# A bidirectional recurrence cut into 512, 512, 512, 511 and 2 tokens in place of five pieces of 410, with earlier positions and longer gating operations

## The diff under test

The own chunk's windows become 512, 512, 512, 511 and 2 tokens. The first slot's positions are loaded ahead of the weights, and VectorE makes their angles, and ScalarE their sines and the first block's squares, before the input weights are scaled. The gate branch's weights are loaded in two halves behind the others and scaled by ScalarE in iterations 1 and 3 in place of once at the start. The two copies that set up the shared key's table for each block go from VectorE to GpSimd. In the 12 windows of the other chunks two VectorE operations of the gating take two and four channel tiles at once in place of one.

```diff
-        wsz = [(CH + 1) // nwo + (1 if i < (CH + 1) % nwo else 0) for i in range(nwo)]
+        wsz = [512] * (nwo - 2) + [511, 2]
...
+        def g_step(w):
+            return 2 if wins[w][0] == "slot" else 1
+        def b_step(w):
+            return 4 if wins[w][0] == "slot" else 1
+        def g_of(w, ct):
+            return ct - ct % g_step(w)
+        def b_of(w, ct):
+            return ct - ct % b_step(w)
...
             sp.dma_start(out=PP, in_=pp_d).then_inc(pp_in.s, pp_in.tick16("pp"))
+            sp.dma_start(out=RP0.bitcast(I32), in_=posk[0]).then_inc(pos_in[0].s, pos_in[0].tick16("k", 0))
...
-            sp.dma_start(out=STGY3, in_=w_in[:, 512:1280].rearrange("(k p) c -> p k c", p=128)).then_inc(wy_in.s, wy_in.tick16("w"))
-            for s in range(4):
-                if s >= 1:
-                    sp.wait_ge(rope.s, rope.at("cast", s - 1))
+            sp.wait_ge(wx.s, wx.at("all"))
+            sp.wait_ge(wx2.s, wx2.at("all"))
+            for half in range(2):
+                if half:
+                    sp.wait_ge(wy.s, wy.at(0))
+                sp.dma_start(out=STGY3, in_=w_in[half * 512:half * 512 + 512, 512:1280].rearrange("(k p) c -> p k c", p=128)).then_inc(
+                    wy_in.s, wy_in.tick16(half))
+            for s in range(1, 4):
+                sp.wait_ge(rope.s, rope.at("cast", s - 1))
                 sp.dma_start(out=RP0.bitcast(I32), in_=posk[s]).then_inc(pos_in[0].s, pos_in[0].tick16("k", s))
...
+                k = i + 3                                   # GpSimd's loop
+                if 0 <= k < K1:
+                    j = k % NB
+                    if 0 <= w < NL:
+                        pool.wait_ge(xcb.s, xcb.at(w, 3))
+                    pool.wait_ge(rtab.s, rtab.at("gainc", k // NB))
+                    if k >= 1:
+                        pool.wait_ge(kr_e.s, kr_e.at(k - 1))
+                    pool.tensor_copy(out=TABK[64:96], in_=FC[32 * j:32 * j + 32, 0:512]).then_inc(ktab.s, ktab.tick(k, "c"))
+                    pool.wait_ge(ktab.s, ktab.at(k, "c"))
+                    pool.tensor_copy(out=TABK[96:128], in_=FS[32 * j:32 * j + 32, 0:512]).then_inc(ktab.s, ktab.tick(k, "s"))
...
             act.wait_ge(lp.s, lp.at("all"))
+            sines(0)
+            squares_of(0)
             act.wait_ge(wx_in.s, wx_in.at(1))
...
-                if i == -2:
-                    act.wait_ge(wy_in.s, wy_in.at("w"))
-                    for kc in range(8):
-                        ins = act.activation(out=WY3[:, kc, :], in_=STGY3[:, kc, :], func=AF.Copy, scale=ppc("gat", kc))
-                    ins.then_inc(wy.s, wy.tick("all"))
+                if i in (1, 3):
+                    half = i // 2
+                    act.wait_ge(wy_in.s, wy_in.at(half))
+                    for kc in range(4):
+                        ins = act.activation(out=WY3[:, 4 * half + kc, :], in_=STGY3[:, kc, :], func=AF.Copy, scale=ppc("gat", 4 * half + kc))
+                    ins.then_inc(wy.s, wy.tick(half))
...
+            dve.wait_ge(pos_in[0].s, pos_in[0].at("k", 0))
+            slot_angles(dve, 0)
             dve.wait_ge(wx_in.s, wx_in.at(1))
...
-                    dve.tensor_copy(out=TABK[64:96], in_=FC[32 * j:32 * j + 32, 0:512]).then_inc(krt.s, krt.tick(k))
-                    dve.tensor_copy(out=TABK[96:128], in_=FS[32 * j:32 * j + 32, 0:512]).then_inc(rtab.s, rtab.tick(k, "tab"))
-                    dve.wait_ge(rtab.s, rtab.at(k, "tab"))
+                    dve.wait_ge(ktab.s, ktab.at(k, "s"))
...
-                    for ct in range(4):
-                        dve.wait_ge(g_t.s, g_t.at(i, ct, 1))
-                        dve.scalar_tensor_tensor(out=TI3[:, ct, 0:n], in0=TI3[:, ct, 0:n], scalar=1.0, in1=XC3[:, ct, 0:n], op0=ALU.add,
+                    for ct in range(0, 4, g_step(i)):
+                        c = slice(ct, ct + g_step(i))
+                        dve.wait_ge(g_t.s, g_t.at(i, c.stop - 1, 1))
+                        dve.scalar_tensor_tensor(out=TI3[:, c, 0:n], in0=TI3[:, c, 0:n], scalar=1.0, in1=XC3[:, c, 0:n], op0=ALU.add,
                                                  op1=ALU.mult).then_inc(g_i.s, g_i.tick(i, ct))
...
+                    for ct in range(0, 4, b_step(i)):
+                        c = slice(ct, ct + b_step(i))
+                        dve.wait_ge(g_i.s, g_i.at(i, g_of(i, c.stop - 1)))
+                        dve.wait_ge(g_s.s, g_s.at(i, c.stop - 1))
+                        dve.tensor_tensor(out=TI3[:, c, 0:n], in0=TI3[:, c, 0:n], in1=A23[:, c, 0:n], op=ALU.mult).then_inc(g_b.s, g_b.tick(i, ct))
```

More of the change, by code:

```diff
@@ L216, in _write @@
         CQ3 = [f32(2 * 512).rearrange("p (c t) -> p c t", c=2) for _ in range(2)]
-        LRB = f32(-(-(CH + 1) // -(-(CH + 1) // 512)))
+        LRB = f32(512)
         regs[:] = [[pass1_end, ASZ]]
@@ L240, in _write @@
         STGX3 = arena[:, xro_o:xro_o + 8 * 672].rearrange("p (k c) -> p k c", k=8)
-        STGY3 = arena[:, lru_o:lru_o + 8 * 768].rearrange("p (k c) -> p k c", k=8)
+        STGY3 = arena[:, xro_o + 4608:xro_o + 4608 + 4 * 768].rearrange("p (k c) -> p k c", k=4)
         regs[:] = [[keep_end, ASZ]]
@@ L347, in _write @@
         pos_in = [sig("pos_in%d" % i) for i in range(1)]
-        p_mm, p_out, p_act, stash, q_tab = (sig(n) for n in ("p_mm", "p_out", "p_act", "stash", "q_tab"))
+        p_mm, p_out, p_act, stash, q_tab, ktab = (sig(n) for n in ("p_mm", "p_out", "p_act", "stash", "q_tab", "ktab"))
         wg_in = [sig("wg_in%d" % i) for i in range(2)]
@@ L817, in pool_stage_a @@
                     kind, kw, t0, _ = wins[w]
-                    if w == 0:
-                        pool.wait_ge(wy.s, wy.at("all"))
                     if kind == "slot":
@@ L828, in pool_stage_a @@
                         if i >= 0:
-                            pool.wait_ge(g_i.s, g_i.at(i, ct))
+                            pool.wait_ge(g_i.s, g_i.at(i, g_of(i, ct)))
                         pool.tensor_scalar(out=XC3[:, ct, 0:n], in0=tap_src(w, ct, 3), scalar1=PP[:, cwo + ct * 4 + 3:cwo + ct * 4 + 4],
@@ L844, in pool_stage_a @@
                         xt_ld[k % 2].s, xt_ld[k % 2].tick16(k))
+                k = i + 3
[9 more added lines that the diff above has]
+                    pool.tensor_copy(out=TABK[96:128], in_=FS[32 * j:32 * j + 32, 0:512]).then_inc(ktab.s, ktab.tick(k, "s"))
+                    pool.wait_ge(ktab.s, ktab.at(k, "s"))
                 if i == -4:
@@ L961, in pe_stage_a @@
                     if i + 3 == K1:
-                        pe.wait_ge(wy.s, wy.at("all"))
+                        pe.wait_ge(wy.s, wy.at(1))
                     if i + 3 < KB - 1:
@@ L1342, in gate_branch, with sines, squares_of @@
                         act.activation(out=GG3[:, ct, t0:t0 + n], in_=U[ct % 2][:, 0:n], func=AF.Gelu_apprx_tanh).then_inc(gelu.s, gelu.tick(k, ct))
+            def sines(s):
+                for what, y in (("s", FS), ("c", FC)):
+                    act.wait_ge(rope.s, rope.at(what, s))
+                    act.activation(out=y, in_=y, func=AF.Sin, scale=2.0 * np.pi * 0.999999).then_inc(sine.s, sine.tick(what, s))
+            def squares_of(k):
+                act.wait_ge(xt_ld[k % 2].s, xt_ld[k % 2].at(k))
+                if k >= 1:
+                    act.wait_ge(nrm_mm.s, nrm_mm.at("ss", k - 1))
+                act.activation(out=XSQ3, in_=X3[k % 2], func=AF.Square).then_inc(xsq.s, xsq.tick(k))
             act.wait_ge(lp.s, lp.at("all"))
+            sines(0)
+            squares_of(0)
             act.wait_ge(wx_in.s, wx_in.at(1))
@@ L1391, in act_stage_a @@
                         if i >= 1:
-                            act.wait_ge(g_b.s, g_b.at(i - 1, ct))
+                            act.wait_ge(g_b.s, g_b.at(i - 1, b_of(i - 1, ct)))
                         act.activation(out=A23[:, ct, 0:n], in_=TA3[:, ct, 0:n], func=AF.Exp, scale=lcol(0, kw, ct), bias=lcol(0, kw, ct)).then_inc(
@@ L1402, in act_stage_a @@
                 k = i + 3
[L1403 to L1407, removed]
+                if 1 <= k < K1:
+                    squares_of(k)
                 elif k == KB - 1:
@@ L1447, in act_stage_a @@
                     act.activation(out=CKSQ[:, 0:n], in_=CK[k % 2], func=AF.Square).then_inc(kvsq.s, kvsq.tick(k))
-                    act.wait_ge(krt.s, krt.at(k))
+                    act.wait_ge(pj_out.s, pj_out.at(k, 5))
                     act.activation(out=KT[0][0:32, key0:key0 + n], in_=T1[64:96], func=AF.Square).then_inc(krsq.s, krsq.tick(k))
@@ L1456, in act_stage_a @@
                 k = i + 3
[L1457 to L1460, removed]
+                if 1 <= k < K1 and k % NB == 0:
+                    sines(k // NB)
                 gate_branch(i + 2, (2, 3))
@@ L1735, in evac @@
                 elif what == "kr":
-                    r, j = slice(64, 128), t0 // 512
+                    r = slice(64, 128)
                     key0 = s * CH + t0
@@ L1797, in dve_stage_a @@
                 k = i + 3
```

(16 more changed lines are left out.)

## The program it belongs to

```python
h = rms_norm(x, attn_norm)
proj = h @ w_in          # x-branch 512 | gate branch 512 | q-latent 256 | kv-latent 128 | rope key 32
xf = depthwise_conv(proj[..., :512], lru_conv_w[0], lru_conv_b[0], 3, 0)
xb = depthwise_conv(proj[..., :512], lru_conv_w[1], lru_conv_b[1], 0, 3)
hf = rg_lru(xf, ..., reverse=False)
hb = rg_lru(xb, ..., reverse=True)
lru_out = (hf + hb) * gelu(proj[..., 512:1024])
# rg_lru: r, i = sigmoid(block_diag(x, w_a) + b_a), sigmoid(block_diag(x, w_i) + b_i)
#         a = exp(-8 r softplus(-lam));  b = sqrt(1 - a*a) * (i * x);  h[t] = a[t] h[t-1] + b[t]
# shared rotary key: k_rope rotated by cos, sin of positions * inv_freq
```

## The kernel as it stood

| what | value |
|---|---|
| time, median of 3 runs (lowest to highest) | 2637.43 us (2637.21 to 2638.16) |
| the profiled execution's own time | 2634.89 us |
| its span on the slowest core | 2633.3 us |
| busy share: TensorE, VectorE, ScalarE, GpSimd | 80%, 64%, 75%, 11% |
| chain of waits: TensorE, VectorE, issue, ScalarE | 56%, 21%, 13%, 7% |
| busy from 200 to 300 us: TensorE, VectorE, ScalarE, GpSimd | 59.4, 88.8, 79.1, 29.0 us |
| busy from 600 to 650 us (of 50): the same four | 10.9, 46.1, 40.3, 17.9 us |

### Its profile

The page is one execution under the profiler, slowest core; times in us unless marked ns, Lnnn a source line. Parts: engine busy times, 40 slices in busy tenths (PEclk is TensorE's granted clock), DMA queues, the critical chain, the costliest instruction groups (busy, mean ns, idle before and its releaser), DMA issues.

```text
span 2633.3 us, 40223 instructions; the slowest of 8 cores (2626.8 to 2633.3 us)
## 1 busy us (share of the span) xinstructions
PE 2108.0 (80%) x11326; PEld 927.6 (35%) x11538; DVE 1698.3 (64%) x2864; ACT 1973.5 (75%) x2455; POOL 297.2 (11%) x329
## 2 busy tenths in 40 slices
PE   4655656552179899999999999999967779999998
PEld 1222222220044343434444334434433334555543
DVE  3898888899755463645445453613365469988977
ACT  4877878787579899999998989999956655444431
POOL 1222223332200000000000000000000001000000
PEclk9877777885589999999999999999988889999999
DMA  8323222311210000000000000023000205433413
GB/s 157 43 33 50 33 36 33 40 29 27 40 17 1 1 1 1 1 1 1 1 1 1 1 1 1 1 64 105 11 15 1 25 9 53 49 30 43 45 17 128
DMA packets 91047, 75.70 MB, mean 29 GB/s; under 512 B 55378, under 2 KB 78034, under 8 KB 90836
## 3 DMA queue, kind: packets, MB, share of 16 engines
q0 software_dynamic: 81664, 46.54, 14.5%
q1 hardware_dynamic: 9172, 26.56, 3.2%
HBM read 111.24 MB, written 8.39 MB: 45 GB/s over the span
## 4 chain that ended last, share of the span: by engine, by line
PE 56%; DVE 21%; issue 13%; ACT 7%; DMA 1%; DVEq 1%; POOL 1%; SPq 0%; ACTq 0%; another core or an unknown queue 0%; POOLq 0%
PE psum L1071 15%; PE psum L1083 14%; PE psum L1291 9%; DVE arena L1767 5%; PE psum L1303 5%; DVE arena L1883 3%; ACT arena L1524 3%; PE psum L908 2%; PE psum L1208 2%; DVE arena L2244 1%; PE psum L1163 1%; PE psum L1134 1%; PE psum L923 1%; DMA arena<-posk 1%; ACT arena L1547 1%
## 5 line engine op out<-in xcount | busy, mean ns | idle before, releaser
L1524 ACT ACTIVATE arena<-psum,arena 128x1024 bf16<-128x1024 f32 x1024 | 1059.9, 1110 | 76.5 <-PE psum L1071 69.9
L1071 PE MATMUL psum<-arena 128*128 128x512 bf16 x2017 | 607.6, 381 | 9.5 <-ACT arena L1524 5.5
L1083 PE MATMUL psum<-arena 128*128 128x512 bf16 x1953 | 593.3, 381 | 23.0 <-DVE arena L1999 13.5
L1654 ACT ACTIVATE arena<-psum,arena 128x410 f32<-128x410 f32 (+1 forms) x220 | 150.0, 691 | 254.2 <-PE psum L1291 222.0
L1291 PE MATMUL psum<-arena 128*128 128x412 bf16 (+1 forms) x1760 | 325.4, 340 | 5.6 <-DVE arena L2244 2.0
L2244 DVE SCALAR_TENSOR_TENSOR arena<-psum,arena 128x410 f32<-128x410 f32 (+1 forms) x440 | 274.5, 642 | 50.7 <-ACT arena L1654 26.4
L1071 PEld LDWEIGHTS psum<-arena 128*128 128x128 bf16 x2048 | 160.2, 96 | 329.5 <-issue 263.9
L908 PE MATMUL psum<-arena 128*128 128x512 bf16 (+1 forms) x989 | 251.1, 407 | 29.6 <-DVE arena L1732 15.9
L1291 PEld LDWEIGHTS psum<-arena 128*128 128x128 bf16 x1760 | 171.5, 98 | 153.6 <-issue 17.3
L1083 PEld LDWEIGHTS psum<-arena 128*128 128x128 bf16 x2048 | 164.3, 97 | 151.5 <-issue 25.2
L1767 DVE SCALAR_TENSOR_TENSOR arena<-arena 128x512 f32<-128x512 f32 (+2 forms) x264 | 191.4, 727 | 25.5 <-DVE arena L1745 3.9
(11 more groups left out here) (262 smaller groups left out, 2720.0 us busy)
## 6 DMA issues: line engine op xcount, KB each, us to landing
arena<-xt POOLq DMA_DIRECT2D x20, 1024.0 KB, 9.2
arena<-w_up POOLq DMA_DIRECT2D x44, 256.0 KB, 6.8
arena<-xo SPq DMA_DIRECT2D x16, 512.0 KB, 7.2
out<-arena SPq DMA_DIRECT2D x16, 512.0 KB, 6.1
arena<-w_down POOLq DMA_DIRECT2D x4, 1280.0 KB, 14.9
arena<-w_in SPq DMA_DIRECT2D x1, 3072.0 KB, 32.6
arena<-w_in SPq DMA_DIRECT2D x1, 2048.0 KB, 13.6
arena<-w_mem_kv POOLq DMA_DIRECT2D x1, 2048.0 KB, 16.0
```

What stands on the lines that cost most here:

```text
L1071: ins = pe.matmul(ps[2 * (i % 2) + half], lhsT=kt[:, t * 128:(t + 1) * 128], rhs=qt[:, q0 + 512 * half:q0 + 512 * (half + 1)], start=True, ...
L1083: ins = pe.matmul(ps[4 + half], lhsT=vv3[:, t, :], rhs=PT[i % 4][:, 512 * half:512 * (half + 1)], start=(t == 0), stop=(t == NKT - 1))
L1524: act.activation(out=PT[i % 4], in_=psum[:, b:b + 1024], func=AF.Exp, scale=RK[h % 2][:, i % NKT:i % NKT + 1]).then_inc(ex.s, ex.tick(i))
L1654: act.activation(out=c_[:, 0:n], in_=ps[(2 * it + s) % 5][:, 1:n + 1], func=AF.Identity, scale=PP[:, fwo + 3 * chn + 1:fwo + 3 * chn + 2], ...
```

## Measured

About level: a run takes 0.41% less time than it did.

The changed kernel takes 2626 us (2625.8 to 2627.1), against 2637.4 us before; the ratio is 0.9959, with a 95% interval of 0.9944 to 0.9974, so 10.8 us less (7 to 15). Three of its six timed runs fell into a disturbed state of one die, and these are left out of every comparison here; with them its median would read 2661 us.

The account below looks back on a forecast made before the run. The prediction took VectorE, the fullest engine in the first stage's recurrence loop, as what sets the loop. Its terms, 11 + 18 + 4 - 3 = 30 us, gave 2607 us, with 2590 to 2624 us as the range.

Parts of the forecast that it names:

- The start: Before the first projection's eviction: positions sent first finish the angles before the weights come; 9 to 12 us less, say 11.
- Scaling the gate weights inside ScalarE's loop: In the first stage's loop instead of ahead of it: gives back about 3 us.
- Table copies and longer operations: Recurrence loop: 14.6 us (copies) and 12.5 us (longer operations) of VectorE time saved; two thirds counted, 18 us.
- what shortens VectorE's turn there should shorten the loop: First stage's recurrence loop: VectorE is the fullest engine, 88.8 us busy against ScalarE's 79.1 from 200 to 300 us.
- The pieces: Own chunk: four pieces of 512 plus a fixed cost equal five of 410; nothing counted for throughput.
- four of 512 and a fixed cost equal five of 410, tap for tap: Own chunk's taps on VectorE: 4 x 776 + 210 ns against 5 x 663 ns, so no throughput change.
- The drain: After the last piece, whose final normalisation alone takes 2.3 us: shrinks by an estimated 4 us.
- The strongest rival: Own chunk: 512-token pieces take 32 us, two-token pieces 20; loses about 40 us, ending at 2647 us; slower had 0.07.

## Looking back

### Why the forecast of 30 us became 11

The main cause of the gain is the earlier start. With the start alone changed, the recurrence's stage ended 11.2 us sooner and the kernel took 2623 us, 3 us less than with everything changed. The rest of the change took 3.5 us back at the stage's end. With the pieces alone put back to 410 the stage ended 7.6 us sooner: the unequal pieces cost 12.1 us in the own chunk's windows and 2.1 ahead of them, and the shorter drain gives back only 6.0 (these add up to the 7.6 within 0.6 us). The table copies and the longer operations together bring 4.1 us, the difference at the stage's end between two kernels with the early start and pieces of 410, one with them (700.1 us) and one without (704.2 us).

**The start (11 us forecast): right.** The first eviction came 9.0 us earlier on the slowest core and then waited for the projection, as forecast. With the start alone changed the first window closed 10.3 us earlier on the mean of the cores (105.7 to 95.4 us). Scaling the gate weights inside ScalarE's loop was to cost 3 us; with the start alone changed the 11 further windows of the other chunks took 344.4 us against 344.5, so it cost nothing.

**Table copies and longer operations (18 us forecast, 4.1 measured): the step that failed was "what shortens VectorE's turn there should shorten the loop".** VectorE's busy share of 89% was read as a limit, and two thirds of 27 us counted off its operations as time taken off the loop. Much of the 27 us never left VectorE: with the early start and pieces of 410 in both kernels, the two parts together took its busy time over the whole kernel from 1698.4 to 1691.1 us, 7 us less. The timeline of one window of the kernel before shows what the loop passes through (L1886 closing copy, L1373 a tanh on ScalarE, L923 gate matmuls and L908 projection on TensorE, L1732 eviction, L1877 gating product, L1883 scan):

```profile
294.79 0.17 DVE L1886 COPY arena<-arena 128x4 f32<-128x4 f32 x1
...
295.05 0.69 ACT L1373 ACTIVATE arena<-psum,arena 128x512 f32<-128x512 f32 x1 [1.28 <-DVE arena L1886]
...
295.99 1.74 PE L923 MATMUL psum<-arena 128*128 128x512 bf16 x3 [3.69 <-ACT arena L1373]
...
296.96 1.89 DVE L1841 SCALAR_TENSOR_TENSOR arena<-arena 128x512 f32<-128x512 f32 x3
...
297.95 9.45 PE L908 MATMUL psum<-arena 128*128 128x512 bf16 x32 [0.22 <-issue]
...
301.67 0.69 DVE L1732 TENSOR_TENSOR arena<-psum,arena 128x512 f32<-128x512 f32 x1 [1.67 <-PE psum L908]
...
315.86 2.90 DVE L1877 TENSOR_TENSOR arena<-arena 128x512 f32<-128x512 f32 x4
...
316.08 0.94 POOL L836 CAST arena<-arena 128x512 bf16<-128x512 f32 x1 [4.59 <-DVE arena L1767]
...
318.69 4.80 DVE L1883 TENSOR_TENSOR_SCAN arena<-arena 128x512 f32<-128x512 f32 x4
...
323.59 0.17 DVE L1886 COPY arena<-arena 128x4 f32<-128x4 f32 x1
```

The same window of the changed kernel (L953 gate matmuls, L871 and L873 GpSimd's two table copies):

```profile
284.22 0.17 DVE L1924 COPY arena<-arena 128x4 f32<-128x4 f32 x1
...
284.49 0.69 ACT L1417 ACTIVATE arena<-psum,arena 128x512 f32<-128x512 f32 x1 [1.50 <-DVE arena L1924]
...
285.42 2.17 PE L953 MATMUL psum<-arena 128*128 128x512 bf16 x4 [3.90 <-ACT arena L1417]
...
288.75 1.69 DVE L1878 SCALAR_TENSOR_TENSOR arena<-arena 128x1024 f32<-128x1024 f32 x1 [1.09 <-ACT arena L1417]
...
291.10 0.69 DVE L1773 TENSOR_TENSOR arena<-psum,arena 128x512 f32<-128x512 f32 x1 [0.65 <-PE psum L938]
...
304.61 2.29 DVE L1915 TENSOR_TENSOR arena<-arena 128x2048 f32<-128x2048 f32 x1
304.82 2.54 POOL L853 CAST arena<-arena 128x512 bf16<-128x512 f32 x1 [3.68 <-DVE arena L1806]
...
307.13 5.52 DVE L1921 TENSOR_TENSOR_SCAN arena<-arena 128x512 f32<-128x512 f32 x4 [0.24 <-DVE arena L1915]
...
308.31 0.60 POOL L871 COPY arena<-arena 32x512 f32<-32x512 f32 x1
...
309.05 1.36 POOL L873 COPY arena<-arena 32x512 f32<-32x512 f32 x1
...
312.75 0.17 DVE L1924 COPY arena<-arena 128x4 f32<-128x4 f32 x1
```

- From the closing copy to the third eviction both take 6.88 us: ScalarE's tanh waits for the copy, TensorE's gate matmuls for the tanh, the projection stands behind these in TensorE's order, and the eviction waits for it. The first of the two longer operations (L1841, now L1878) lies inside this stretch, so what it could save would be saved from a wait. It saved nearly nothing: its mean is 1370 ns for 1024 columns, against 703 ns for 512 before.
- From that eviction to the gating product it is 14.19 us before and 13.51 us after: the two copies are gone, but only 0.68 us is won.
- From the gating product to the next closing copy it is 7.73 us before and 8.14 us after. The one long product takes 2.29 us where the four took 2.90, but the scan now waits 0.24 us for it and starts 2.52 us after the product's start in place of 2.83; and the scans take 5.52 us in place of 4.80, with GpSimd's two copies beside them.

In all the window takes 28.53 us for 28.80. With the copies alone put back on VectorE, the 11 windows took 4.1 us more and the stage 3.8, where the forecast had taken 14.6 us off VectorE for them. In the stretch from 80 to 450 us the copies were busy for 10.1 us on VectorE, and with them on GpSimd the scans took 62.7 us in place of 59.3 and the long products 29.4 in place of 27.5: about half came back through VectorE's own operations, a cost that the forecast put at nothing.

With the longer operations undone and the pieces put back to 410 as well, the windows took 344.4 us in place of 346.4. Of these 2.0 us 1.6 lie in the last window, which makes the taps of the first own piece, and belong to the pieces: the 12.5 us of VectorE time counted for the longer operations brought nothing. Both results bear on the Trainium skill's page Perfetto Trace Analysis, section Optimizing Scalar/DVE Operations, which says that grouping into larger operations can help where the engine is saturated, and that moving work between VectorE and GpSimd might not help. The trace agrees with the first in that VectorE has idle time before the eviction in both windows shown (1.67 and 0.65 us) and the grouping brought nothing; on the second it shows a part of the gain lost, 4.1 us being left of the copies' 10.1.

**The pieces (nothing forecast for throughput, 12.1 us lost in the own chunk's windows): the step that failed was "four of 512 and a fixed cost equal five of 410, tap for tap".** It summed one engine's operations. With the pieces alone put back to 410 the forward windows went from 134.1 to 128.8 us, the backward ones from 129.6 to 122.8, and the kernel was 7 us faster than the changed one. A loop iteration holds the gates of one piece and the taps of the next, so a two-token piece empties one engine in one iteration and another engine in the next. The timeline of the changed kernel around the forward two-token piece (L913 is GpSimd's copy of the piece before, L1806 the taps of the piece after):

```profile
542.54 2.53 DVE L1915 TENSOR_TENSOR arena<-arena 128x511 f32<-128x511 f32 x4 [1.72 <-ACT arena L1443]
...
549.88 0.17 DVE L1924 COPY arena<-arena 128x4 f32<-128x4 f32 x1
549.92 1.89 POOL L913 CAST arena<-arena 128x2044 bf16<-128x2044 f32 x1 [7.52 <-DVE arena L1921]
...
551.95 0.26 ACT L1417 ACTIVATE arena<-psum,arena 128x2 f32<-128x2 f32 x1 [1.31 <-POOL arena L913]
...
557.45 0.69 DVE L1791 TENSOR_TENSOR arena<-psum,arena 128x512 f32<-128x512 f32 x1 [2.96 <-PE psum L938]
...
567.33 2.48 DVE L1806 SCALAR_TENSOR_TENSOR arena<-arena 128x512 f32<-128x512 f32 x3
...
569.72 0.37 DVE L1915 TENSOR_TENSOR arena<-arena 128x2 f32<-128x2 f32 x4
...
571.08 0.17 DVE L1924 COPY arena<-arena 128x4 f32<-128x4 f32 x1
```

In the iteration before, VectorE has next to no taps and waits 1.72 us for ScalarE's square roots of 511 columns; in the iteration of the piece itself the gates are short, but GpSimd's copy, the projection and the whole taps of the next 512 tokens still run, 21.2 us from copy to copy against 24.4 us for a piece of 410. That this imbalance makes the forward loss is read from the trace and was not isolated. In the backward direction 5.1 us of the loss is something else: the last piece's exponentials and square root ran on 511 columns, because the program took the width of the piece before. With that alone mended the backward windows took 124.5 us in place of 129.6 and the kernel 2622 us. So of the pieces' loss 5.1 us was a width left over and not a price of short pieces.

**The drain (4 us forecast, 6.1 measured): right in kind, somewhat larger.** The last piece's normalisation, the 2.3 us that the forecast pointed to, now covers one token: its four operations take 0.61 us where those of 408 columns took 2.31. What the forecast did not name is that two products before it also shrink, from 1632 columns and 1.86 us each to 4 columns and 0.17 us.

**The strongest rival** was that the two-token pieces would take 20 us each and those of 512 grow in proportion, ending at 2647 us. Of the first half the forward piece came true (21.2 us on the slowest core); the backward one took 17.7, but 12.6 once its width was mended. The second half did not: the pieces of 512 and 511 took 28 us on the mean, not 32. The 26.0 us that this rival scaled up was the second longest of the five backward pieces of 410, which take 20.7 to 28.1 us (slowest core). So the own chunk's windows lost 11.5 us against the kernel before, not 40, and the start kept the sum faster.

### What to carry to other kernels

A busy share of 89% doesn't make an engine the limit of a loop: follow one turn of the loop through all engines, and count only what lies behind its last wait. Work that moves to another engine isn't gone: look at what it will run beside, and how long those operations take then. A piece of two tokens in a software pipeline can cost most of an iteration, because the iteration also carries the neighbours' work. When a size becomes much smaller in one place, look in the trace for operations that still have the old width.

### What was not expected of the hardware

GpSimd's cast of 128 x 512 took 0.94 us beside four short products on VectorE, 0.61 us when it began beside an eviction from PSUM, and 2.54 us when it fell beside one product of 2048 columns that itself took 2.29 us: it ended 0.46 us after the product. The scans' mean rose from 1294 to 1365 ns when GpSimd's two table copies came beside them, with nothing else changed. The Trainium skill's page SBUF — State Buffer, section Who interferes with whom, says that a VectorE instruction with two inputs in SBUF contends with a GpSimd instruction that reads SBUF; the product and the scan are such instructions, and the trace agrees.

The part of the program behind the recurrence took 1911.7 to 1919.8 us, as means over the cores, in kernels that don't differ there. The difference goes with the granted TensorE clock. Behind the stage the changed kernel stood at the lower level, 1.2 GHz, for 124 us in all (mean granted clock 0.968), and the kernel with the table copies back on VectorE for 139 us (0.964); the rest ran at 2.4 GHz. Half of that difference, 7.7 us, is the time that TensorE loses at half the clock, and 8.1 us was the difference in time. In all six kernels the time behind the stage, less half of its time at 1.2 GHz, is 1849 to 1853 us. What made the clock differ the runs don't show, so differences in the total of under about 8 us were read here from the stage's own marks.
